# A scan whose weight low parts are made by ScalarE and an accumulating DMA instead of VectorE

## What was changed

For the units that are split within the scan (16 of 174), ScalarE writes minus the high part into the low part's buffer right behind the high part. One slot later GpSimd issues a DMA that reads the raw unit from HBM a second time and adds it into that buffer. Another slot later GpSimd waits for this DMA and counts the low part as done, which both TensorE and the loading queue wait for. VectorE's subtraction is gone from the scan's slots; one subtraction in the second slot (unit 1) stays with it.

```diff
+    def minus_hi(self, act, n, slot):
+        K = self.K
+        act.wait_ge(K.w_hi_done, n + 1)
+        self.nc.scalar.activation(K.wlo[slot][:, :], K.whi[slot][:, :].bitcast(F32), ACT.Copy, scale=-1.0).then_inc(K.w_minus_done, 1)
+
+    def add_raw(self, pool, n, slot):
+        K = self.K
+        pool.wait_ge(K.w_minus_done, K.lows_added[n])
+        src = K.w_stream[n:n + 1].rearrange("o p c -> p (o c)")
+        self.nc.gpsimd.dma_start(K.wlo[slot][:, :], src, accum_op=ALU.add).then_inc(K.w_added, 16)
+
+    def added(self, pool, n):
+        K = self.K
+        pool.wait_ge(K.w_added, 16 * K.lows_added[n])
+        pool.sem_inc(K.w_lo_done, 1)
...
         for q in range(SLOTQ):
             a, b, f = ssd_steps(q)
+            for u in last_pieces(q - 1):
+                S.add_raw(pool, U_ZG + u + 2, u % 2)
+            for u in last_pieces(q - 2):
+                S.added(pool, U_ZG + u + 2)
             g, k = (q - 2) // NT, (q - 2) % NT
             if 0 <= g < GROUPS:
                 carry(g, k)
...
+        for u in last_pieces(SLOTQ - 2):
+            S.added(pool, U_ZG + u + 2)
         K.clear_previous(pool)
         K.leave(pool)
...
             for u in last_pieces(q):
                 S.hi(act, U_ZG + u + 2, u % 2)
+                S.minus_hi(act, U_ZG + u + 2, u % 2)
         K.leave(act)
...
             if b is not None:
                 mix(b)
-            for u in last_pieces(q - 1):
-                S.lo(dve, U_ZG + u + 2, u % 2)
         K.leave(dve)
...
+        K.w_minus_done, K.w_added, K.lows_added = sem("w_minus_done"), sem("w_added"), {U_ZG + 2 + u: u + 1 for u in range(N_ZG)}
```

## The program it belongs to

```python
def token_mixer(h, init_f, init_b, ctx_k, ctx_v, pos, lp):
    proj = h @ lp['w_in']
    z, xbc, dt_f, dt_b, q, k, v, g_a, g_b = jnp.split(proj, idx, axis=-1)
    ...
    y_f, s_f = ssd_scan(xs, dt_f, lp['a_log_f'], bm, cm, init_f)
    y_b, s_b = ssd_scan(fl(xs), fl(dt_b), lp['a_log_b'], fl(bm), fl(cm), init_b)
    y = y_f + fl(y_b) + lp['d_skip'][:, None] * xs
    y = rmsnorm(y.reshape(bsz, t, SSD_D_INNER) * jax.nn.silu(z), lp['ssd_norm_w'])
    y_a = y @ lp['w_ssd_out']
    ...
    merged = jax.nn.sigmoid(g_a) * y_a + jax.nn.sigmoid(g_b) * y_b2
    return merged @ lp['w_o'], s_f, s_b, k, v
```

## Baseline

| | before |
|---|---|
| time, median of 3 runs | 2654.79 us (2651.77 to 2656.08) |
| profiled execution: its own time, its span | 2656.86 us, 2655.1 us |
| scan, 597 to 1024 us: TensorE busy | 370.81 us of 427 |
| VectorE busy there | 275.78 us |
| ScalarE busy there | 245.08 us |
| GpSimd busy there | 206.30 us |
| share of the DMA engines there | 0.52 |

### Its profile

The page is one execution under the profiler, slowest core; times in us unless marked ns, Lnnn a source line. Parts: engine busy times, 40 slices in busy tenths (PEclk is TensorE's granted clock), DMA queues, the critical chain, the costliest instruction groups (busy, mean ns, idle before and its releaser), DMA issues.

```text
span 2655.1 us, 38230 instructions
## 1 busy us (share of the span) xinstructions
PE 2458.8 (93%) x14858; PEld 2160.3 (81%) x14858; DVE 2071.0 (78%) x3567; ACT 1123.1 (42%) x1907; POOL 790.4 (30%) x543
## 2 busy tenths in 40 slices
PE   5889999998989988997998887999999999999997
PEld 4778888897778777996886786888888888788886
DVE  3667777733767674434999796999999999999999
ACT  4335565634656654214434682333333233223333
POOL 0000000003555550100343583443333434343431
PEclk9999999999999998998999998999999999999998
DMA  7421122235555455332213489999999999999996
GB/s 306 178 102 69 68 88 68 88 129 183 138 195 156 139 144 180 138 122 103 78 57 119 154 234 397 417 417 417 413 418 416 417 414 416 405 407 417 418 407 248
DMA packets 177670, 642.59 MB, mean 242 GB/s; under 512 B 15600, under 2 KB 84304, under 8 KB 117072
## 3 DMA queue, kind: packets, MB, share of 16 engines
q1 hardware_dynamic: 125680, 341.24, 34.6%
q0 software_dynamic: 36864, 268.45, 24.6%
q10 hardware_dynamic: 14944, 30.44, 4.4%
HBM read 580.23 MB, written 59.72 MB: 241 GB/s over the span
## 4 chain that ended last, share of the span: by engine, by line
PE 70%; DVE 18%; DMA 5%; issue 3%; ACT 3%; POOL 0%; SPq 0%; DVEq 0%; ACTq 0%; PEld 0%; PEldq 0%; POOLq 0%
PE c_pp L896 8%; PE p_py L2608 4%; PE p_py L2610 4%; PE p_py L2609 4%; PE p_pa L2591 4%; PE p_pa L2593 4%; PE p_pa L2592 4%; PE o_ps L1703 4%; PE e_ps L2408 4%; PE s_pg L1420 3%; PE p_py L2622 2%; DMA w_raw<-in_w_stream 2%; PE g_ps L1104 2%; DVE p_uv L2729 2%; DVE merged L2746 2%
## 5 line engine op out<-in xcount | busy, mean ns | idle before, releaser
L2573 POOL DMA_INDIRECT p_uv<-in_uv_rows,merged x256 | 397.8, 1554 | 618.4 <-DVE merged L2746 557.9
L2591 PE MATMUL p_pa<-h2D,w_hi 128*128 128x384 f32 x896 | 317.9, 355 | 20.1 <-DVE w_lo L2700 19.9
L2746 DVE SCALAR_TENSOR_TENSOR merged<-p_uv,p_sw,merged 128x1024 f32<-128x1024 f32 x256 | 328.6, 1284 | 8.2 <-DVE p_sw L2736 1.1
L2729 DVE CUSTOM_DVE_ANT_0 p_uv<-p_uv,merged 128x1024 f32<-128x1024 f32 x256 | 308.1, 1219 | 11.0 <-DMA p_uv<-in_uv_rows,merged 11.0
L2593 PE MATMUL p_pa<-h2D,w_lo 128*128 128x384 f32 x896 | 302.2, 337 | 0.0
L2592 PE MATMUL p_pa<-h2D,w_hi 128*128 128x384 f32 x896 | 302.2, 337 | 0.0
L2642 ACT ACTIVATE w_hi<-w_raw 128x2048 fp32r<-128x2048 f32 x110 | 210.4, 1913 | 152.4 <-PE p_py L2610 94.1
L2700 DVE TENSOR_TENSOR w_lo<-w_raw,w_hi 128x2048 fp32r<-128x2048 f32 x110 | 251.7, 2288 | 22.3 <-ACT w_hi L2642 22.0
L2608 PE MATMUL p_py<-w_hi,p_wh 128*128 128x512 f32 x672 | 265.6, 395 | 1.9 <-DVE w_lo L2700 1.9
L2610 PE MATMUL p_py<-w_hi,p_wl 128*128 128x512 f32 x672 | 265.3, 395 | 0.0
L2609 PE MATMUL p_py<-w_lo,p_wh 128*128 128x512 f32 x672 | 265.1, 394 | 0.0
(11 more groups left out here) (409 smaller groups left out, 5867.4 us busy)
## 6 DMA issues: line engine op xcount, KB each, us to landing
w_raw<-in_w_stream SPq DMA_DIRECT2D x174, 1024.0 KB
g_pairs<-e_st SPq DMA_DIRECT2D x5, 4096.0 KB, 16.9
p_g<-g_pairs SPq DMA_DIRECT2D x64, 320.0 KB
s_sums<-sum_rows ACTq DMA_DIRECT2D x38, 512.0 KB, 5.2
t_ada<-in_w_ada SPq DMA_DIRECT2D x16, 1024.0 KB, 7.1
xc_dram<-c_xc SPq DMA_DIRECT2D x8, 1284.0 KB, 5.4
p_ve<-in_v_early SPq DMA_DIRECT2D x8, 1024.0 KB, 13.1
r_ur<-in_u_early ACTq DMA_DIRECT2D x14, 512.0 KB, 3.7
```

Of the source, the lines that this page charges most:

```text
L2573: nc.gpsimd.indirect_dma_start(uv[:, k % RING, :], None, K.uv_rows, bass.IndirectOffsetOnAxis(K.sidx[:, t, c:c + 1], 0)).then_inc(K.gather ...
L2591: nc.tensor.matmul(ps_a[m][:, :], wh[:, k, cols], K.h2D[0][:, k, :], start=k == 0, stop=False)
L2729: nc.vector.tensor_tensor_reduce(uv[:, b, 0:D], uv[:, b, 0:D], K.hrow[:, t, :], 1.0, 0.0, ALU.mult, ALU.add, sa[:, at:at + 1]).then_inc(do ...
L2746: nc.vector.scalar_tensor_tensor(ys[:, t, :], uv[:, b, D:2 * D], sw[:, at:at + 1], ys[:, t, :], ALU.mult, ALU.add).then_inc(v_done, 1)
```

## Forecast, written ahead of the run

TensorE was taken to set the scan's pace, idling on chains through ScalarE and VectorE; 5.9 us saved against 7.6 us lost (1.7 worse) plus 3 us at the end took 2654.8 to about 2659.5 us, range 2643 to 2678.

## Measured

Change in run time: +0.71%.

| | before | changed |
|---|---|---|
| time, median of 6 runs each | 2654.94 us | 2674.3 us (2670.5 to 2678.86) |
| ratio, 95% interval | | 1.0071 [1.0053, 1.0089] |
| profiled execution: its own time, its span | 2656.86 us, 2655.1 us | 2672.59 us, 2670.8 us |

The change made the kernel some 19 us slower. I split the scan's stretch of each trace in two: the body, from the start of the scan's first high part on ScalarE to the start of its last, and the tail, from there to the first load of the next phase. The phases ahead of the scan end a few microseconds earlier or later in each execution, and this split leaves that out. Before: body 404.1 us (598.6 to 1002.7), tail 11.2 us (to 1013.86). After: body 417.2 us (596.0 to 1013.2), tail 15.5 us (to 1028.71). So 13.1 us of the loss lie in the body and 4.3 us in the tail.

The account below looks back on a forecast made before the run.

Parts of the forecast that it names:

- TensorE sets the pace: In the scan, TensorE is busy 371 of 427 us and idles 56 us, mostly where the ScalarE-VectorE chain outlasts a slot's matmuls.
- the sum: Over the whole kernel: 1.7 us worse mid-scan plus 3 us at the scan's end, 2654.8 becoming about 2659.5 us.
- The credit: On VectorE in the scan, of 16 subtractions removed only three on the chain (2.28, 1.38, 2.28 us) count: 5.9 us saved.
- The debit on ScalarE: Behind high parts ahead of exponentials, four of 16 new passes stand on the chain, about 1.9 us each: 7.6 us lost.
- The 16 DMA issues and landings: On GpSimd, issues take about 25 us within 158 us of waiting; landings within a 9 us slot, so TensorE doesn't wait.
- The end of the phase: At the scan's end, negation 1.9, issue 1.6 and transfer 7.3 us precede clearing semaphores: 2 to 4 us later.
- The strongest way to the other side: In nearly all 16 slots, the shorter VectorE queue saves perhaps 0.8 us each while ScalarE's pass hides: 2642 us.
- its high edge: Top of the forecast range, 2678 us: a transfer slow enough to hold GpSimd for some slots.

## Review

### Why the prediction was right in direction and too small in size

The main cause of the 19 us is the place of ScalarE's added pass, ahead of the next slot's exponentials and evacuations (copies out of the matmul banks). A slot is one step of the scan's software pipeline; the scan's body is the stretch from the start of its first high part on ScalarE to the start of its last, and its tail reaches from there to the first load of the next phase. In kernels without subtractions and without the DMA, the pass put there alone lengthens the body from 393.4 to 415.6 us; moved behind that work it leaves it at 395.8 us, with ScalarE nearly as busy (262.4 against 264.0 us).

By the traces, each term being one kernel against the next: taking the subtractions off VectorE, -10.7 us. ScalarE's pass in the change's place: +22.2 us in the body, -1.0 us in the tail. GpSimd waiting for that pass: +0.7 us. The DMA: +0.9 us in the body, +5.3 us at the end of the phase. The sum, +17.4 us, is by construction the difference between the traces before and after; the medians of the times say 19.4 us. Each term rests on one trace per kernel, so those below about 1 us say no more than small.

- That TensorE sets the pace, and idles where the chain through ScalarE and VectorE is longer than its matmuls: right as far as it goes. It was idle 44.0 us of the body before and 48.3 us after. But its busy time isn't fixed, as the sum took it to be: it grew from 360.1 to 368.9 us, two thirds of the body's 13.1 us.
- The credit, three subtractions in the chain, 5.9 us: too small. Leaving the subtractions out alone gave 9.2 us by the medians and 10.7 us in the body. From one high part to the next, 7.7 us were gained in the three stretches whose chain held a subtraction and 2.9 us in two others. Of the whole, 2.9 us are TensorE's busy time, with 24 us in place of 31 us of the body at the 1.2 GHz level, so a wait that goes can give back more than its own length.
- The debit on ScalarE, four passes of 1.9 us on the chain, 7.6 us: this is the step that failed. Its mechanism, the delay of the next exponentials, was right as far as it went, but the term was 22.2 us. I counted the high parts that lay on the old chain, and a pass that is added behind work with little slack makes new slots critical: in the changed kernel the chain passes through the new pass in slots at 692, 742, 773, 801, 845, 898, 929 and 957 us, besides the last one at 1015 us. And I took the delay for its only price. ScalarE also empties the single bank of the z projection, so TensorE waited for it (6.9 us in 14 waits before, 16.4 us in 21 after), and it ran longer at the lower clock: with the pass alone, 11.5 of the 22.2 us are more busy time for the same matmuls, with 44 us of the body at the 1.2 GHz level in place of 24.
- The 16 DMA issues and landings, expected to fit into GpSimd's slack with a landing within a slot of 9 us: right in the main. An issue took 0.88 us in the median and not 1.55, a landing 8.0 to 9.7 us, and GpSimd waited 26.8 us for landings in 13 waits. In the body the chain of the changed kernel passes through two landings (at 627.6 and 982.2 us), but that cost little: with the wait moved to another engine the body got only 1.1 us shorter, with the DMA left out 0.9 us. The interval of the time's ratio with the wait moved (1.0047 to 1.0081) overlaps the changed kernel's (1.0053 to 1.0089).
- The end of the phase, 2 to 4 us later: nearly right, 4.3 us. The estimate of 7.3 us for the landing was a little short of 8.08 us, and clearing the old semaphores behind it took about 1.9 us (1025.46 to 1027.32 us).
- The strongest way to the other side, where the shorter VectorE queue helps everywhere and the pass hides, 2642 us: it didn't come about with the pass where the change put it. With the pass behind the next slot's exponentials and copies, and no DMA, the kernel took 2645.59 us. What the whole change would take with the pass moved wasn't tried.

So the forecast made the same error twice, with opposite signs: both terms were read from one chain, as if only what lies on it could cost or gain, and at its own length. The credit was low by about 5 us and the debit by about 15 us, and a part of the second was hidden by the first. That the measured 2674.3 us lies inside the range, 2643 to 2678, is in part luck: its high edge was put to a transfer that holds GpSimd for some slots, and the DMA cost 0.9 us in the body.

The traces show how long TensorE ran at the lower clock, but which wait brought on which of these stretches was followed in one step only (around 747 us).

### What to carry to other kernels

Work moved to a less busy engine is priced by what stands behind it in that engine's order, and by who waits for that: ScalarE was busy only 58% of the scan's body before, and 16 passes of 1.9 us cost 22 us of it in one place and 2 us in another. How often an instruction stands on the critical chain of before is no bound for a delay (four times counted, 7.6 us, against 22.2 us measured), since a delay draws new slots into the chain; look at the slack of each instruction behind it instead. Where a change makes TensorE wait longer between steps, look for a stretch at half clock behind the wait, and count that too.

### What the runs showed of the hardware

- The accumulating DMA of 1 MB took 8.0 us at least, 8.2 us in the median and 9.7 us at most from issue to landing; plain loads of the same unit by the loading queue had a median of 5.8 us in the same stretch of that kernel. The Trainium skill, "DMA: Bandwidth & Descriptors", section "Anatomy of one DMA — SWDGE (gpsimd) path", fits a DMA issued by GpSimd as 2.0 us plus bytes / 436e3, an estimate of 4.4 us here. The measurement decides: 8.2 us. How much of the difference is the adding and how much the other transfers beside it (the DMA engines were 0.68 busy in the body) no run here shows.

```profile
DMA to landing us min/median/max: 8.0/8.2/9.7
```

- GpSimd's issue of the direct DMA took 0.88 us in the median, its gather of as many bytes 1.56 us.
- In a wait of TensorE of 2.67 us in one piece the granted clock fell to 0.50, and it stood there from 747.2 to 753 us, while the matmuls ran again.
- Clearing the old semaphores took GpSimd 1.9 us at the end of the phase (1025.46 to 1027.32 us), and with the DMA's landing ahead of it this stood on the chain.
